# Recurrent stage: six low parts of weights subtracted by VectorE in place of GpSimd

## The edit

The subtraction of the low parts of tiles 2 to 7 of the recurrent stage leaves GpSimd's loop and is put into VectorE's, behind the taps of tile n - 2. Ahead of the first one VectorE waits until the low parts before it are counted.

```diff
         def rec_dve(dve, ch):
@@
                 rec_taps(dve, n, ch)
+                if n == 0:
+                    dve.wait_ge(w_lo, xr_t(LEAD))
+                if n + LEAD < DC:
+                    split_lo(dve, xr_t(n) + LEAD)
                 if n >= REC_LAG:
                     rec_input(dve, n - REC_LAG)
@@
         def rec_pool(pool):
 
             for n in range(DC + REC_LAG):
-                if n + LEAD < DC:
-                    split_lo(pool, xr_t(n) + LEAD)
                 if n >= REC_LAG:
                     ins = scan_starts(pool, n - REC_LAG)
```

## The program it belongs to

```python
def recurrent_mixer(xn, h0, conv_buf, w_in, conv_w, conv_b, w_a, b_a, w_i, b_i, lam, w_out):
    z = xn @ w_in
    xr, gate_in = z[..., :LRU_WIDTH], z[..., LRU_WIDTH:]
    gate = jax.nn.gelu(gate_in, approximate=True)
    xc, new_buf = causal_dwconv(xr, conv_buf, conv_w, conv_b)      # width 4
    y, h_last = rglru(xc, h0, w_a, b_a, w_i, b_i, lam)             # two gates, then h_t = a_t*h_{t-1} + b_t
    return (y * gate) @ w_out, h_last, new_buf
```

## The kernel as it stood

| | before |
|---|---|
| time, median of 3 (us) | 1020.57 (1010.89 to 1041.71) |
| the profiled execution's own time (us) | 1017.88 |
| its span, slowest core (us) | 1016.1 |
| spans of the 8 cores (us) | 1007.6 to 1016.1 |
| busy: TensorE / VectorE / ScalarE / GpSimd | 95% / 63% / 45% / 37% |
| recurrent stage, about (us from the span's start) | 789 to 886 |

### Its profile

How to read it: one execution, slowest core, us unless ns; L and a number is a source line. 1 busy time by engine, 2 the same in 40 slices (tenths; PEclk the granted TensorE clock), 3 DMA queues, 4 the chain that set the end, 5 groups by cost and what they waited for, 6 DMA issues and landing times.

```text
span 1016.1 us, 17282 instructions; the slowest of 8 cores (1007.6 to 1016.1 us)
## 1 busy us (share of the span) xinstructions
PE 967.9 (95%) x6912; PEld 853.1 (84%) x6912; DVE 635.4 (63%) x1134; ACT 459.8 (45%) x826; POOL 377.4 (37%) x303
## 2 busy tenths in 40 slices
PE   5998999998998999999999999999999997999997
PEld 4988876665998999999999999999999995456664
DVE  4157867776454549885156761267742788789886
ACT  5254637666553442222112221122233486868874
POOL 2531536400652464444443434344446663100000
PEclk9999999999999999999999999999999999888889
DMA  7241421100001334644232332323325715599950
GB/s 207 67 79 51 104 57 48 36 1 1 1 1 43 92 107 119 135 129 131 85 103 84 98 90 87 101 84 102 86 89 140 229 43 165 170 319 317 318 203 16
DMA packets 142164, 110.21 MB, mean 108 GB/s; under 512 B 21510, under 2 KB 120526, under 8 KB 142071
## 3 DMA queue, kind: packets, MB, share of 16 engines
q1 hardware_dynamic: 140484, 105.63, 35.8%
q0 software_dynamic: 1280, 2.36, 0.8%
q10 hardware_dynamic: 320, 1.11, 0.4%
HBM read 108.58 MB, written 0.51 MB: 107 GB/s over the span
## 4 chain that ended last, share of the span: by engine, by line
PE 79%; DVE 11%; ACT 5%; issue 3%; DMA 2%; POOL 0%; SPq 0%; DVEq 0%; ACTq 0%; POOLq 0%
PE ps L264 17%; PE ps L265 17%; PE ps L267 17%; PE ps L2409 3%; PE ps L2410 3%; PE ps L2411 3%; PE ps L1121 2%; PE ps L296 2%; PE ps L1148 2%; DVE arena L2193 2%; PE ps L1355 2%; PE ps L1357 2%; PE ps L1356 2%; PE ps L2053 2%; PE ps L1137 1%
## 5 line engine op out<-in xcount | busy, mean ns | idle before, releaser
L264 PE MATMUL ps<-split,whi 128*128 128x260 f32 x1600 | 452.3, 287 | 9.0 <-DVE split L336 3.3
L265 PE MATMUL ps<-split,whi 128*128 128x260 f32 x1600 | 447.7, 284 | 0.0
L267 PE MATMUL ps<-split,wlo 128*128 128x260 f32 x1600 | 428.4, 283 | 0.0
L258 POOL TENSOR_TENSOR wlo<-raw,whi 128x1024 fp32r<-128x1024 f32 x98 | 241.2, 2462 | 263.0 <-ACT whi L233 262.9
L264 PEld LDWEIGHTS ps<-split,whi 128*128 128x128 f32 x1600 | 303.8, 190 | 12.1 <-issue 8.4
L265 PEld LDWEIGHTS ps<-split,whi 128*128 128x128 f32 x1600 | 304.1, 190 | 0.2
L267 PEld LDWEIGHTS ps<-split,wlo 128*128 128x128 f32 x1600 | 292.6, 190 | 0.0
L233 ACT CAST whi<-raw 128x1024 fp32r<-128x1024 f32 x98 | 102.2, 1043 | 170.6 <-DMA raw<-in_ffn_w_up 111.3
L371 DVE TENSOR_TENSOR xT<-xT,ps 128x520 f32<-128x520 f32 x24 | 16.7, 697 | 99.1 <-PE ps L267 99.1
L2402 DVE TENSOR_TENSOR split<-arena,hi_ring 128x1024 fp32r<-128x1024 f32 x56 | 65.0, 1220 | 5.6 <-ACT hi_ring L2395 5.6
L1850 ACT ACTIVATE arena<-arena 128x522 f32<-128x522 f32 x24 | 15.4, 642 | 112.8 <-DVE arena L1908 112.8
(11 more groups left out here) (371 smaller groups left out, 1647.6 us busy)
## 6 DMA issues: line engine op xcount, KB each, us to landing
raw<-in_ffn_w_up SPq DMA_DIRECT2D x48, 512.0 KB, 4.1
arena<-in_ffn_w_up SPq DMA_DIRECT2D x10, 2048.0 KB, 21.7
raw<-in_ffn_w_down SPq DMA_DIRECT2D x24, 512.0 KB, 3.6
arena<-in_ffn_w_down SPq DMA_DIRECT2D x4, 2048.0 KB, 21.4
raw<-in_attn_w_o SPq DMA_DIRECT2D x8, 512.0 KB, 4.7
raw<-in_rec_w_in SPq DMA_DIRECT2D x8, 512.0 KB, 6.2
raw<-in_attn_w_down SPq DMA_DIRECT2D x6, 512.0 KB, 8.6
raw<-in_attn_w_uq SPq DMA_DIRECT2D x48, 64.0 KB, 2.8
```

What stands on the lines that cost most here:

```text
L258: pool.tensor_tensor(wlo[:, t % RING, :], raw[:, t % RING, :], f32(whi[:, t % RING, :]), ALU.subtract).then_inc(w_lo, 1)
L264: pe.matmul(o, wh, a, start=first, stop=False)
L265: pe.matmul(o, wh, b, start=False, stop=False)
L267: mm = pe.matmul(o, wl, a, start=False, stop=last)
```

## On the chip

The changed kernel is 0.7% faster than the kernel before in the first comparison, and 0.4% in a second one in which both were also profiled on one chip.

The account below looks back on a forecast made before the run. The room was TensorE's 5.6 us wait for ScalarE's gates, which hang on VectorE's taps and scans. Some 4 us off 1020.6 gave 1016.6, put at 1015 us since the profiled execution took 1017.9; range 1006 to 1027.

Parts of the forecast that it names:

- The stalls: In the recurrent stage, VectorE work that meets GpSimd's low parts loses about 2.2 us each time, 10 us in all.
- The price on VectorE: Six 128 x 1024 subtractions added to VectorE in the recurrent stage, 1.22 us each, 7.3 us together.
- The new waits: TensorE would wait 2 us for the third tile's low part; the last one's wait would replace an old one.
- The sum: VectorE gains about 3 us over the stage, not all of it counting; the stage ends some 4 us sooner.
- The end: The weight stream restarts only after the stage's last copy, so the stage's 4 us should reach the kernel's end.
- The other side: Taps stay stretched or each TensorE tile waits for VectorE: 7.3 us added, about 1028 us; slower by over 2%: 0.02.

## Looking back

### Why the prediction came near, and what it missed

**The forecast.** The prediction had the recurrent stage end 4 us sooner and the kernel go from 1020.6 to 1015 us. The median went from 1020.63 to 1009.58 us in the first comparison, twice the step that was forecast; measured on one chip the stage is 4.7 us shorter and the kernel 3.7 us faster.

**The main cause.** The kernel became faster (0.9963 of the kernel before on one chip, 0.9929 in the first comparison) because VectorE is no longer held up by GpSimd's 128 x 1024 subtractions of 2.4 us. Shown: with such subtractions put back on GpSimd alone, on data that nobody reads, three taps of the changed kernel stretch from 2.37 to 4.28 us again, the recurrent stage goes from 91.3 to 99.1 us, and the kernel takes 1.0035 of the one before. With the subtractions made by no engine the stage takes 88.3 us, 7.6 us less than the 95.9 us of the kernel before. That GpSimd's own lateness is not the cause is seen in the kernel before, where from the stage's first tile on no engine's wait ends on GpSimd's work.

**The stalls.** The prediction put the held-up time of VectorE at 10 us, from stretches of about 2.2 us each; the traces give 8.1 us in the taps and 2.2 us in a scan, 10.3 us. The Trainium skill, page "SBUF — State Buffer", section "Who interferes with whom", says that a VectorE instruction with two SBUF inputs contends with a GpSimd instruction that reads SBUF, and that the one which comes second blocks wholly. The traces agree in which instructions suffer: the taps and the scan, with two SBUF inputs, lose some 2 us each where most of a subtraction meets them, while an addition that has one of its inputs in PSUM is not stretched beside the same GpSimd subtraction. GpSimd and VectorE, the kernel before, timeline:

```profile
798.02 2.41 POOL L258 TENSOR_TENSOR wlo<-raw,whi 128x1024 fp32r<-128x1024 f32 x1
798.12 0.43 DVE L1783 TENSOR_TENSOR arena<-ps,work 128x260 f32<-128x260 f32 x1
```

It takes 0.43 us there and 0.42 to 0.43 us where GpSimd is idle. On the order the rows fit as well. Where the first tap began 0.23 us ahead of GpSimd's subtraction (at 819.75 us), that tap took 0.85 us, the subtraction 2.86 us in place of 2.40, and the next tap 2.8 us. A tap that began while GpSimd's instruction before the subtraction was still running (at 805.12 us) took 3.0 us, and the subtraction 2.40 us. That the port is the reason is the page's word; the runs show the stretch and who causes it.

**The price on VectorE.** Predicted 6 x 1.22 = 7.3 us, measured 7.3 us. What of it counted is less: with the low parts made by no engine the stage takes 88.3 us, 3.0 us less than in the changed kernel.

**The new waits.** Predicted: TensorE waits 2 us for the third tile's low part, and for the last one's too, in place of its waits for the gates. Measured: two waits, 3.7 to 3.8 us together on every core, and of the 5.3 to 5.6 us for ScalarE's first gate function at most 0.3 us left. The prediction did not count a third wait that went with them, 0.2 or 1.7 us by core, for ScalarE's second gate function.

**The sum.** The 4 us of the stage did not follow from the prediction's terms: it had VectorE gain 10 - 7.3, about 3 us, said that not all of it counts, and still put the stage 4 us shorter. Measured, the stretch was worth 7.6 us of the stage and the work on VectorE 3.0 us, which leaves 4.7 us; the kernel is 0.37% faster (0.13 to 0.62%), 3.7 us of 1013. So the sizes on VectorE were right and the nearness of the sum is in part luck. One term was missing, TensorE's granted clock. In the kernel before TensorE waits 3.6 us ahead of the gates of tile 5, the clock then stands at 0.50 (1.2 GHz), and these gates and the output-gate product behind them lose 2.5 us in the mean; that is gone. Against it the clock falls behind the new waits on some cores, so that the end of the last tile's product comes at 58.6, 60.2 or 61.7 us of the stage, 1.2 us later in the mean. Five-microsecond windows of the core with 61.7 us show 0.66 behind the first wait and 0.73 behind the second; those of a core with 58.6 us show 1.00 throughout. How such a loss follows from a wait was shown by making TensorE wait 3.1 to 4.6 us ahead of the gates of tile 5 in the changed kernel: the clock cost 1.9 to 2.7 us more. Alone it does not decide. With TensorE kept busy in its waits the kernel before held the full clock behind the longest of them and took 0.9987 (0.9967 to 1.0006) of its time, as the rest of the stage then took 1.2 us longer, behind VectorE and ScalarE. The Trainium skill, page "TensorE: Matmul & The Clock Gate", Part 1, has the clock at 1.2 GHz in an idle state and at 2.4 GHz in a busy one, and the windows agree with 0.50 and 1.00.

**The end.** The prediction also took it that the part behind the stage moves along as a block, so that 4 us there are 4 us at the end. It held on one chip: 119.4 and 119.6 us of feed-forward part before and after. In the first comparison this step missed. Four cores ran that part of the kernel before at a granted clock of 0.84 to 0.86 and took 124.7 to 127.1 us, while the changed kernel took 118.6 to 120.0 us. The prediction read that execution's end as the kernel's own. That the first ratio owes its larger gain to this is likely, as the profiled execution shows it, but the timed executions behind it have no traces that would prove it. The kernel before alone does not bring it about: in its second profile the part takes 118.6 to 119.6 us on all cores. Why that die's clock was lower is not shown.

**The other side.** The prediction's way to 1028 us was that the stretch stays and the 7.3 us come on top. That is what the changed kernel with subtractions on GpSimd as well makes of it: 1.0035 of the kernel before, about 3.5 us slower and not 7.3. Part of the added work falls into waits: VectorE's waits for ScalarE ahead of its taps are 6.7 us there, against 10.3 us in the kernel before.

### What to carry to other kernels

Before giving VectorE's neighbour work "for free", look at VectorE's own durations beside it: one instruction at 3.0 us where its like takes 0.77 is the sign, and the stretch, summed, is the helper's price in VectorE's time. Here moving the GpSimd operation onto VectorE, the busier engine, paid with 10.3 us of stretch against 7.3 us of work. What either was worth was less, 7.6 and 3.0 us of the stage, so check which consumer waits behind VectorE's order before and after. And compare the parts of the kernel that the change does not touch, core by core: a die that ran slower there can make a small gain look larger (here 0.7% in one comparison and 0.4% in the other).

### What the runs showed of the hardware

- GpSimd's subtraction of 128 x 1024 took 2.35 to 2.86 us, also when VectorE worked beside it, and VectorE's three taps 3.76 to 4.64 us instead of 2.37 us (2.68 us where only a subtraction's end met them). So almost all of the loss fell on VectorE. A VectorE copy of 128 x 3, with one SBUF input, was long too, 2.23 us beside another GpSimd operation of 128 x 1024 in both kernels and 0.16 us elsewhere; whether GpSimd causes that was not tried. The Trainium skill, page "GPSIMD Engine Reference", section "Key points", has VectorE about twice as fast in elementwise work; the traces agree, with 1.22 us for the same subtraction.
- A wait of TensorE of 3.1 to 4.6 us cost 1.9 to 2.7 us more in the work behind it through the granted clock, and two waits of 1.7 to 2.0 us together cost 0, 1.5 or 3.1 us, differing from core to core in one execution.
- Four cores of one die ran a feed-forward part of 118.5 us at a granted clock of 0.84 to 0.86 in 124.7 to 127.1 us, in one execution of a kernel that elsewhere ran it at 0.98 to 1.00.
